# Output projection of a hybrid transformer block: where the routing transposes, the logits and the exponential stand in the order of each engine

**Profile.** One profiled execution on the slowest core, in us unless ns is written; L12 is line 12 of the kernel. 1 busy time (PEld: TensorE's weight loads), 2 busy tenths in 40 slices (PEclk: granted clock), 3 DMA queues, 4 the chain that ended last, 5 costly groups with the idle time before them and its releaser, 6 DMA issues. The chain is left out here.

```text
span 2912.1 us, 43435 instructions
## 1 busy us (share of the span) xinstructions
PE 2544.3 (87%) x17870; PEld 2010.8 (69%) x17870; DVE 1871.8 (64%) x1846; ACT 1390.3 (48%) x1353; POOL 1402.0 (48%) x589
## 2 busy tenths in 40 slices
PE   3885978899888999898798935999999999999998
PEld 1653856578756777676676724888888888888886
DVE  5455556466233333333545476899999999999997
ACT  4352245345222222222443323666767667666664
POOL 2231258422132233221442033977777777777775
PEclk7997889999989999999898967999999999999999
DMA  5432100113222222221552244999999999999995
GB/s 204 139 122 72 59 1 1 35 55 111 92 97 86 78 81 96 74 74 49 216 218 81 87 202 174 373 372 372 375 373 375 375 371 374 374 372 375 374 376 187
DMA packets 102925, 576.51 MB, mean 198 GB/s; under 512 B 9973, under 2 KB 45941, under 8 KB 74618
## 3 DMA queue, kind: packets, MB, share of 16 engines
q1 hardware_dynamic: 95290, 537.70, 48.7%
q0 software_dynamic: 4608, 16.78, 2.4%
q10 hardware_dynamic: 2880, 19.92, 1.8%
HBM read 530.85 MB, written 43.52 MB: 197 GB/s over the span
## 5 line engine op out<-in xcount | busy, mean ns | idle before, releaser
L2527 DVE TENSOR_TENSOR moe_w_low<-moe_w,moe_w_high_sb 128x3072 fp32r<-128x3072 f32 x189 | 910.6, 4830 | 92.9 <-ACT moe_w_high_sb L2480 92.9
L2372 POOL TENSOR_TENSOR moe_w_low<-moe_w,moe_w_high_sb 128x1024 fp32r<-128x1024 f32 (+1 forms) x192 | 769.2, 4064 | 401.0 <-ACT moe_w_high_sb L2480 399.6
L2480 ACT CAST moe_w_high_sb<-moe_w 128x4096 fp32r<-128x4096 f32 x192 | 699.3, 3642 | 157.3 <-PE ps L2401 144.7
L2401 PE MATMUL ps<-moe_w_high_sb,moe_xT_high 128*128 128x512 f32 x1024 | 404.8, 395 | 24.0 <-POOL moe_w_low L2372 19.8
L2401 PE MATMUL ps<-moe_w_high_sb,moe_xT_low 128*128 128x512 f32 x1024 | 399.9, 390 | 0.0
L2401 PE MATMUL ps<-moe_w_low,moe_xT_high 128*128 128x512 f32 x1024 | 399.7, 390 | 0.0
L2401 PEld LDWEIGHTS ps<-moe_w_high_sb,moe_xT_high 128*128 128x128 f32 x1024 | 192.8, 188 | 72.7 <-POOL moe_w_low L2372 31.2
L2401 PEld LDWEIGHTS ps<-moe_w_high_sb,moe_xT_low 128*128 128x128 f32 x1024 | 192.8, 188 | 40.9
L2401 PEld LDWEIGHTS ps<-moe_w_low,moe_xT_high 128*128 128x128 f32 x1024 | 192.9, 188 | 38.8
L2401 PE MATMUL ps<-moe_w_high_sb,moe_hiddenT_high 128*128 128x512 f32 x512 | 203.7, 398 | 0.0
L2401 PE MATMUL ps<-moe_w_high_sb,moe_hiddenT_low 128*128 128x512 f32 x512 | 199.7, 390 | 0.0
(11 more groups left out here) (393 smaller groups left out, 5276.9 us busy)
## 6 DMA issues: line engine op xcount, KB each, us to landing
moe_w<-w_experts SPq DMA_DIRECT2D x192, 2048.0 KB, 9.8
late_w_sb<-w_ada SPq DMA_DIRECT2D x32, 512.0 KB, 4.8
gdns_tiles<-gdn_tiles ACTq DMA_DIRECT2D x16, 1024.0 KB, 5.9
gate_logits<-gain_and_affinities SPq DMA_DIRECT2D x48, 256.0 KB, 2.1
mix_w_branch<-w_mix SPq DMA_DIRECT2D x16, 768.0 KB, 6.6
mix_sigmoids<-gate_logits SPq DMA_DIRECT2D x16, 768.0 KB, 4.4
w_ada_sb<-w_ada SPq DMA_DIRECT2D x8, 1024.0 KB, 12.2
gdn_w_in<-w_cols SPq DMA_DIRECT2D x16, 512.0 KB, 4.3
```

The costliest lines, as they stand in the source:

```text
L2372: g.tensor_tensor(wl[j % RING][:, a:], w[j % RING][:, a:], wh[:, j % SPLIT, a:].bitcast(F32), ALU.subtract).then_inc(s_lop, 1)
L2401: mm = nc.tensor.matmul(out, lhs(a, k), rhs(b, k), start=(first and n == 0 and m == 0), stop=(last and n == len(ks) - 1 and m == 2))
L2480: nc.scalar.copy(wh[:, j % SPLIT, :], w[j % RING][:]).then_inc(s_hi, 1)
L2527: v.tensor_tensor(wl[j % RING][:, 0:DVE_COLS], w[j % RING][:, 0:DVE_COLS], wh[:, j % SPLIT, 0:DVE_COLS].bitcast(F32), ALU.subtract).then_i ...
```

**Starting point.**

| what | before |
|---|---|
| time, median of 3 (lowest to highest) | 2910.92 us (2908.06 to 2916.13) |
| the profiled execution: its time, its span | 2913.89 us, 2912.1 us |
| first matmul of the stage, first top-k instruction | 1561.6 us, 1707.2 us |
| busy in the span: TensorE, VectorE, ScalarE, GpSimd | 87%, 64%, 48%, 48% |
| routing work on TensorE: eight transposes of h2; logits of one tile | 1.04 us; 1.96 us |
| last tile: end of transposing the tile before, h2 written, logits done | 1689.3 us, 1697.5 us, 1704.3 us |

**Computes.**

```python
ox = mixed @ w_out
x  = x + mx[2] * ox
hx = modulate(rmsnorm(x, norm2_g), mx[3], mx[4])     # "h2" in the kernel
aff = jax.nn.softmax(hx @ w_router, axis=-1)         # 1024 x 16
gates, idx = lax.top_k(jnp.swapaxes(aff, 1, 2), 128) # per expert, needs all tokens
```

**Change tried.** On TensorE the routing of a tile falls into parts. The transposes of h2 of tile t-1 now stand inside the product of tile t, behind its seventh weight block (k == 6); the transpose of the probabilities of tile t-2 stands behind its fifth block (k == 4); only the logits stand behind the product. On ScalarE the split of the following tile's input comes first, then the copy of the transposes, and the exponential of tile t-1 comes behind the square and ahead of the root of tile t. On VectorE the softmax of tile t-1 is split in the same manner: the maximum behind x1, the normalising behind the mean, and the column of `affT` one tile later.

```diff
--- before.py
+++ after.py
@@ -2172,7 +2172,7 @@
 
         @block.tensor
         def _(pe):
-            def route(t):
+            def turn_h2(t):
                 pe.wait_ge(s_h2, t + 1)
                 if t:
                     pe.wait_ge(s_tk, t)
@@ -2180,8 +2180,8 @@
                     tr = nc.tensor.transpose(ps[:, 4 + k // 4, (k % 4) * P:(k % 4 + 1) * P],
                                              h2[:, t % 2, k * P:(k + 1) * P], core.k("ident"))
                 tr.then_inc(s_tr, 1)
-                if t:
-                    turn_probs(t - 1)
+
+            def logits(t):
                 pe.wait_ge(s_tk, t + 1)
                 if t:
                     pe.wait_ge(s_ex, t)
@@ -2207,10 +2207,16 @@
                         for n in range(2):
                             mm = nc.tensor.matmul(ps[:, 2 * (t % 2) + n, :], a, b[:, k, 512 * n:512 * n + 512],
                                                   start=(k == 0 and m == 0), stop=(k == KD - 1 and m == 2))
+                    if k == 4 and t >= 2:
+                        turn_probs(t - 2)
+                    if k == 6 and t:
+                        turn_h2(t - 1)
                 mm.then_inc(s_mm, 1)
                 if t:
-                    route(t - 1)
-            route(XT - 1)
+                    logits(t - 1)
+            turn_probs(XT - 2)
+            turn_h2(XT - 1)
+            logits(XT - 1)
             turn_probs(XT - 1)
 
         @block.scalar
@@ -2237,18 +2243,18 @@
             for k in range(KD):
                 nc.scalar.copy(w_high[:, k, :], w[:, k, :]).then_inc(s_wh, 1)
             for t in range(XT):
+                if t + 1 < XT:
+                    keep_high(t + 1)
                 if t:
                     keep_turned(t - 1)
-                if t + 1 < XT:
-                    keep_high(t + 1)
                 act.wait_ge(s_x1, t + 1)
                 if t:
                     act.wait_ge(s_ss, t)
                 nc.scalar.activation(junk, x1[:, t % 2, :], ACT.Square, accum_out=st[:, 0:1]).then_inc(s_sq, 1)
+                if t:
+                    route(t - 1)
                 act.wait_ge(s_ss, t + 1)
                 nc.scalar.activation(st[:, 2:3], st[:, 1:2], ACT.Sqrt).then_inc(s_rt, 1)
-                if t:
-                    route(t - 1)
             keep_turned(XT - 1)
             route(XT - 1)
 
@@ -2263,12 +2269,16 @@
             v = nc.vector
             step = Serial(dve, s_dve)
 
-            def softmax(t):
+            def largest(t):
                 dve.wait_ge(s_lg, t + 1)
                 v.tensor_reduce(st[:, 5:6], ps[:, 6, 0:NE], AX, ALU.max, negate=True).then_inc(s_mx, 1)
+
+            def probs(t):
                 dve.wait_ge(s_ex, t + 1)
                 step(v.reciprocal(st[:, 7:8], st[:, 6:7]))
                 v.tensor_scalar(pr[:, t % 2, :], pr[:, t % 2, :], st[:, 7:8], None, ALU.mult).then_inc(s_pr, 1)
+
+            def keep_column(t):
                 dve.wait_ge(s_pt, t + 1)
                 v.tensor_copy(affT[:, t * P:(t + 1) * P], ps[0:NE, 7, 0:P]).then_inc(s_ak, 1)
 
@@ -2292,8 +2302,12 @@
                     dve.wait_ge(s_sq, t - 1)
                 step(v.tensor_tensor(x1[:, b, :], ps[:, 2 * b:2 * b + 2, :].rearrange("p b n -> p (b n)"), rows[:, 0, :], ALU.mult))
                 v.tensor_tensor(x1[:, b, :], x1[:, b, :], x[:, b, :], ALU.add).then_inc(s_x1, 1)
+                if t:
+                    largest(t - 1)
                 dve.wait_ge(s_sq, t + 1)
                 v.tensor_scalar(st[:, 1:2], st[:, 0:1], 1.0 / D, EPS, ALU.mult, ALU.add).then_inc(s_ss, 1)
+                if t:
+                    probs(t - 1)
                 dve.wait_ge(s_rt, t + 1)
                 step(v.reciprocal(st[:, 3:4], st[:, 2:3]))
                 if t >= 2:
@@ -2301,9 +2315,12 @@
                     dve.wait_ge(s_tr, t - 1)
                 step(v.scalar_tensor_tensor(h2[:, b, :], x1[:, b, :], st[:, 3:4], rows[:, 1, :], ALU.mult, ALU.mult))
                 v.tensor_tensor(h2[:, b, :], h2[:, b, :], rows[:, 2, :], ALU.add).then_inc(s_h2, 1)
-                if t:
-                    softmax(t - 1)
-            softmax(XT - 1)
+                if t >= 2:
+                    keep_column(t - 2)
+            keep_column(XT - 2)
+            largest(XT - 1)
+            probs(XT - 1)
+            keep_column(XT - 1)
             dve.wait_ge(s_ak, XT)
 
 
```

**Forecast.** TensorE was taken to bound the output projection: periods of 17.04 falling to about 14.0 us save 18 us; against 1.1 us of transposes and a longer end, net about 16 us, giving 2895 us, range 2889 to 2904 us.

**Effect.** The kernel needs nearly the same time, 0.37% less.

| | before | after |
|---|---|---|
| time, median of 8 (lowest to highest) | 2913.20 us (2908.06 to 2916.33) | 2902.93 us (2897.35 to 2906.49) |
| the profiled execution: its time, its span | 2913.89 us, 2912.1 us | 2903.56 us, 2901.7 us |
| first tile's product read (VectorE) to first top-k instruction | 131.77 us | 121.77 us |
| from there to the end of the span | 1204.9 us | 1205.2 us |

The change makes the kernel faster by 10 us: the ratio is 0.9963, with a 95% interval of 0.9951 to 0.9975. All of it lies in the output projection, from 1575.44 to 1707.21 us before and from 1574.75 to 1696.52 us after. What follows takes as long as it did, so the gain passes through whole.

A forecast was written before the change was run, and what follows sets the result against it.

The forecast's parts named there:

- faster by over 0.3%: Whole kernel: the outcome class the prediction favoured, with a chance of 0.80.
- The clock: TensorE, output projection: granted clock averaging 0.90 holds at 1.00 with only logits between products, worth 1.7 us a tile.
- The two old waits: TensorE, each output-projection tile: 0.99 us for the transposes' copy and 0.34 us for the next input's split both go.
- nothing waits: Steady-state output projection: h2 comes 9.7 us after the product, its transposes are due at 11.6 us, so no standing.
- What the exponential cost: Exponential with its 1.28 us table load inside x1 to h2: 7.96 becomes 9.7 us, lengthening the end; 1.1 us repaid.
- The second product: Output projection: the transposes now inside the second product lengthen it by 1.1 us.
- the case that the clock still falls in each tile: Output projection: 10 us of the gain is lost, about 2905 us, within 0.3%; that outcome's chance 0.16.
- The slower case: Output projection: late h2, TensorE stands 2 us inside each product, clock lost twice; period 19.4 us, about 2927 us; slower's chance 0.04.

**Why the prediction was right about the gain and too large in its size.**

The main cause of the measured outcome: between two products TensorE is left with 1.85 us of light work (the logits, matmuls of 16 columns) instead of 4.4 us (transposes, standing and logits). That takes 1.3 us of standing out of each tile and keeps the clock at its full level (1.00 where it had averaged 0.90), worth another 1.6 us: in one execution of a kernel whose clock fell behind some tiles and held behind others, those tiles took 16.7 and 15.1 us. With the transposes moved into the product alone, and nothing else of the change, the kernel took 2893.2 us against 2914.0 us; with all of the change except that these transposes stood behind the product again, this stage (from VectorE's first read of a product to the first top-k instruction) took 127.6 us, against 121.8 us with the whole change and 131.8 us before. The whole change reached only 2902.9 us, because the rest of it makes TensorE stand in the middle of five products, 1.53 us a tile; with the one copy that causes it moved ahead, the kernel took 2895.5 us.

The predicted range, 2889 to 2904 us, holds the measured 2902.9 us by 1 us only, and the time lies that high in it for a wait that the prediction had ruled out. That it was kept is in part luck. The forecast of "faster by over 0.3%" fits the measured 0.37%, but the interval of 0.25% to 0.49% includes 0.3%. The 2895 us were counted from a median of 2910.9 us over three runs; eight runs gave 2913.2 us, so of the predicted gain of 16 us 10.3 us came.

- **The clock.** The prediction said it would hold with only the logits between the products. It did, at 1.00 in every window of the steady state. With the logits computed twice in a row (3.64 us), and no idling, it fell behind each tile's logits and a tile took 17.1 us instead of 13.8 plus 1.8. The prediction's reason, that a window of the experts with 1.4 us of idling had kept the clock at 1.00, showed only that one stand of 1.4 us amid matmuls of 512 columns did not lower it; of light work it said nothing, and the conclusion was right on thinner ground than it seemed. That the clock falls at the start of each product in the kernel before holds for tiles 2 to 7: six times it was 0.50 behind 4.4 us of light work, where the changed kernel has 1.00 behind 1.85 us. The 1.7 us a tile that the prediction gave for it was an estimate, a tenth of 17 us; 3.4 us at 0.50 give the same, and the periods 1.6 us.
- **The two old waits.** The prediction said both would go, 0.99 us for the copy and 0.34 us for the input's split. Both went. The period was said to become about 14.0 us; where nothing else stood, in tile 2, it was 13.77 us. Of the 3.27 us between 17.04 and 13.77, the waits are 1.33, the clock about 1.6 and the logits 0.26 (the next product starts 1.70 us after they do, where they took 1.96 us). Six times 3.27 us is 19.6 us, where the prediction had 18.
- **The step that failed: "nothing waits".** The prediction compared one pair of times in the steady state: h2, written 9.7 us after the product, and its transposes, due at 11.6 us. Both were right or nearly so, 9.65 us and, in tile 2, 11.3 us, and there was no wait there. But the change put a second thing into the product, the transpose of the probabilities behind the fifth block, due 8.6 us after the previous product. It waits for the bank that VectorE's copy of the previous column frees, and this copy had been queued behind h2: 9.65 us, with the copy and the release 10.0 us. The 1.4 us between 8.6 and 10.0 is the standing seen (1.38 us), and by the periods, 15.30 against 13.77 us, five tiles lose 7.7 us. The 9.7 us that the prediction itself had worked out would have shown it, had each wait inside the product been put beside it.
- **What the exponential cost.** It was priced at 1.75 us in the chain from the product to h2 (measured: 9.65 - 7.96 = 1.69 us), and taken to matter at the end only. At the end it did: from TensorE's last product to the top-k the stretch grew from 18.99 to 19.88 us, 0.9 us, where the prediction had 0.65 us. In the steady state it mattered too, through the copy queued behind h2. With the exponential and the normalising put back to where they follow the root and h2, and the rest of the change kept, the kernel took 2893.5 us. On ScalarE the traces have one load of a table right ahead of the root and one ahead of the exponential, each of 1.28 us, in every tile from 2 to 7, both before and after. The change added no load to these tiles. It moved one onto the chain.
- **The second product**, the first with transposes in it, grew by 0.9 us (10.7 to 11.6 us), where the prediction had 1.1 us.
- **The sum.** Shorter periods, the new wait, the second product and the end: -19.6 + 7.7 + 0.9 + 0.9 = -10.1 us, measured -10.0 us in the stage. The predicted 16 us were this sum without the 7.7 us, and with 18 for 19.6.
- **The rivals.** The prediction gave 2905 us for the case that the clock still falls in each tile, which is near the measured time, but by a path that did not happen: the windows show 1.00. The measured shortfall came from standing, not from the clock. The slower case that it named, 2927 us with h2 late by 2 us and the clock lost twice, had the right kind of event, TensorE standing inside a product, but the wrong thing waited for, and the clock held through 1.4 us of it.

**What to carry to other kernels.**

Before moving work into the middle of another engine's stretch, list every wait that the moved piece brings, those that free its target buffer too, and put each release time beside the time at which the piece is now due; one slack that fits says nothing of the next. Look also for a tiny copy behind a long chain: here 0.27 us of VectorE's work, queued behind h2, came as late as h2, 9.65 us after the product, and cost five times 1.53 us. And test the parts of a change one by one: the transposes alone brought 17.8 us in this stage, and 10.0 us together with the rest. Even with the wait taken out, the whole change brought only 18.1 us there, so its other parts were worth 0.3 us.

**What the runs showed of the hardware.**

Light work without standing cost as much clock here as light work with 1.3 us of standing in it: 3.4 us at 0.50 a tile in both. With the logits computed twice, matmuls of 16 columns that keep TensorE busy for 3.64 us, the granted clock fell from 1.00 to 0.50 between two products, six times in six, though the profile calls TensorE 100% busy. With 1.85 us of them between two products, and with 1.4 us of standing inside five products, it stayed at 1.00 in the changed kernel, from 1566.5 to 1682.0 us. Behind 4.0 us of transposes, standing and logits (these transposes put back behind the product) it fell four times and held twice in one execution, in pieces that look alike in the trace. Whether light work of other shapes would do the same was not tried.

The ten runs of that kernel spread over 17 us, where the others' spread over 3 to 9 us. Only the fastest, 2897.95 us, has a trace, and it won its lead before this stage: it reached the stage at 1564.0 us, where the kernel before came at 1575.4 us. The other nine lie within 9.1 us of each other. So the wide spread is no evidence for a clock that varies from run to run; what makes an execution reach the stage 11 us sooner stays open.
